# SiLU as Tanh on ScalarE and a product on VectorE in a gated DeltaNet trunk layer

## The diff under test

SiLU of q, k, v and z was one ScalarE instruction in place. Now ScalarE writes tanh(x/2) into the buffer `d_cb`, and VectorE multiplies (tanh + 1) by x into the row. The result is twice the SiLU; the factor is taken up in the norms' constants, in `root` and in the halved output-norm weight. The decays of the next head, 2, 5, 6 and 5 in the last four scan steps, become two in each step; the filling products per scan step and the steps of the q taps change; and the three runs of identity products on TensorE (`keep_busy`) in the start of the kernel go.

```diff
-def keep_busy(pe, out, ident, n):
-    for _ in range(n):
-        pe.matmul(out, ident, ident, start=True, stop=True)
...
-                pool.tensor_scalar(root[:, :], root[:, :], -1.0, None, ALU.mult).then_inc(S["root"], 1)
+                pool.tensor_scalar(root[:, :], root[:, :], -0.5, None, ALU.mult).then_inc(S["root"], 1)
...
-            def silu(h, s):
+            def silu_tanh(h, s):
                 act.wait_ge(S["taps"], order(h, s) + 1)
-                dst = (k2[:, h % 2, :], v2[:, :], q2[:, :])[s]
-                act.activation(dst, dst, ACT.Silu).then_inc(S["silu"], 1)
+                if order(h, s):
+                    act.wait_ge(S["silu"], order(h, s))
+                if s == 0 and h >= 2:
+                    act.wait_ge(S["z2"], h - 1)
+                act.activation(cb_[:, :], (k2[:, h % 2, :], v2[:, :], q2[:, :])[s], ACT.Tanh, scale=0.5
+                               ).then_inc(S["silu_t"], 1)
...
-            def z_silu(h):
+            def z_tanh(h):
+                act.wait_ge(S["osq"], (h + 1) * NT)
                 act.wait_ge(S["proj_out"], (block_of(h, 3) + 1) * NG)
-                z = row_of(h, 3)[:, PAD_L:PAD_L + CONV]
-                act.activation(z, z, ACT.Silu).then_inc(S["z2"], 1)
+                act.activation(cb_[:, :], row_of(h, 3)[:, PAD_L:PAD_L + CONV], ACT.Tanh, scale=0.5).then_inc(S["z_t"], 1)
...
                     if not last:
+                        decays(h + 1, 2 * s)
+                        decays(h + 1, 2 * s + 1)
                         if s == 0:
                             first_tap(h + 1, 2)
                         elif s == 1:
-                            silu(h + 1, 1)
-                        elif s == 4:
-                            silu(h + 1, 2)
+                            silu_tanh(h + 1, 1)
                         elif s == 5:
+                            silu_tanh(h + 1, 2)
+                        elif s == 7:
                             square_q(h + 1)
-                        for n in range(*((0, 0), (0, 2), (2, 7), (7, 13), (13, NI))[max(s - 4, 0)]):
-                            decays(h + 1, n)
...
-            keep_busy(pe, bank[7][:, 0:P], ident, 9)
             pe.wait_ge(S["silu_c"], 1)
...
-            keep_busy(pe, bank[0][:, 0:P], ident, 23)
             pe.wait_ge(S["x_e"], NT)
...
-            keep_busy(pe, bank[5][:, 0:P], ident, 10)
             pe.wait_ge(S["cum_exp"], 4)
...
-                per_step = (2, 2, 2, 2, 1, 1, 1, 1, 1) if not last else (1, 2, 1, 2, 1, 2, 1, 2, 1)
+                per_step = (1, 2, 2, 2, 2, 1, 2, 1, 0) if not last else (1, 2, 1, 2, 1, 2, 1, 2, 1)
...
+            def silu(h, s):
+                dst = (k2[:, h % 2, :], v2[:, :], q2[:, :])[s]
+                dve.wait_ge(S["silu_t"], order(h, s) + 1)
+                dve.scalar_tensor_tensor(out=dst, in0=cb_[:, :], scalar=1.0, in1=dst, op0=ALU.add,
+                                         op1=ALU.mult).then_inc(S["silu"], 1)
...
+            def z_gate(h):
+                z = row_of(h, 3)[:, PAD_L:PAD_L + CONV]
+                dve.wait_ge(S["z_t"], h + 1)
+                dve.scalar_tensor_tensor(out=z, in0=cb_[:, :], scalar=1.0, in1=z, op0=ALU.add, op1=ALU.mult
+                                         ).then_inc(S["z2"], 1)
...
+            silu(0, 0)
             conv(0, 2, range(TAPS))
             softplus(sct[:, :], lu[:, :], lw[:, :], lr[:, :], ll[:, :], lam, -1.0)
...
+            silu(0, 2)
             conv(0, 1, range(TAPS))
...
                 for k in range(B - 1):
                     solve(k)
-                    if not last and k == 12:
+                    if h and k == 10:
+                        z_gate(h - 1)
+                    elif not last and k == 12:
                         low(block_of(h, 2))
...
                 if not last:
                     conv(h + 1, 0, range(1, TAPS))
                     conv(h + 1, 1, range(1, TAPS))
+                    silu(h + 1, 0)
                 for d in range(DIRS):
                     scaled_queries(d)
...
                     if not last:
-                        if s in (1, 2, 3):
-                            conv(h + 1, 2, (s,))
+                        if s == 2:
+                            silu(h + 1, 1)
+                        elif s in (1, 3, 4):
+                            conv(h + 1, 2, ((1, 3, 4).index(s) + 1,))
+                        elif s == 6:
+                            silu(h + 1, 2)
```

More of the change, by code:

```diff
@@ L245, in front_stage @@
         S = {n: sem("d_" + n) for n in (
-            "w_in", "w_hi", "w_lo",  "proj_mm", "proj_out", "clear", "taps", "tap0", "silu", "sq_q", "ssq_mm", "ssq",
+            "w_in", "w_hi", "w_lo",  "proj_mm", "proj_out", "clear", "taps", "tap0", "silu_t", "silu", "sq_q", "ssq_mm", "ssq",
             "kt", "ssk", "kn", "ssk4", "nc", "root", "kk", "u", "bf", "bb", "bin", "uz", "x_set", "sol", "t1", "t2",
@@ L253, in front_stage @@
             "act_th", "gates_raw", "beta", "cum_mm", "cum_exp", "dec_t", "dec_copy", "dec_out", "gl_in0", "gl_in1", "gl_in2", "gl_mm",
-            "gl_copy", "gl_bias", "gl_row", "gl_out", "o0", "osq", "osum", "ro", "kacc", "z2", "ot", "fin", "own", "tap_x", "xtaps")}
+            "gl_copy", "gl_bias", "gl_row", "gl_out", "o0", "osq", "osum", "ro", "kacc", "z_t", "z2", "ot", "fin", "own", "tap_x", "xtaps")}
         S["oa_store"], S["st_store"] = W.sems["oa_store"], W.sems["st_store"]
@@ L693, in _ @@
             high(3)
-            silu(0, 0)
+            silu_tanh(0, 0)
             for g in range(NG):
                 evac(2, g, row_of(-1, 1))
-            silu(0, 2)
+            silu_tanh(0, 2)
             square_q(0)
@@ L702, in _ @@
             act.wait_ge(S["ssq_mm"], 1)
-            silu(0, 1)
+            silu_tanh(0, 1)
             for h in range(H):
@@ L743, in _ @@
                 if h:
-                    z_silu(h - 1)
+                    z_tanh(h - 1)
                 next_key(h, 2)
@@ L794, in _ @@
                 if not last:
-                    silu(h + 1, 0)
+                    silu_tanh(h + 1, 0)
                 back_out(2, 0)
@@ L836, in _ @@
             branch_sums(H - 1)
-            z_silu(H - 1)
+            z_tanh(H - 1)
             branch_scale(H - 1)
@@ L1200, in _ @@
                     dve.tensor_scalar(R.par[:, B_SCALE:B_SCALE + KT], R.par[:, B_SCALE:B_SCALE + KT], 1.0, None, ALU.add)
-                    link(dve.tensor_scalar(R.par[:, PB_GATE:PB_GATE + 16], R.par[:, PB_GATE:PB_GATE + 16], 0.5, None,
+                    link(dve.tensor_scalar(R.par[:, PB_GATE:PB_GATE + 17], R.par[:, PB_GATE:PB_GATE + 17], 0.5, None,
                                            ALU.mult))
@@ L1290, in _ @@
                 dve.wait_ge(S["ssq_mm"], h + 1)
-                dve.tensor_scalar(ssq[:, h % 2, :], bank[5][:, 0:NT], P * EPS, P * EPS * EPS, ALU.mult,
+                dve.tensor_scalar(ssq[:, h % 2, :], bank[5][:, 0:NT], P * EPS, P * EPS * 4 * EPS, ALU.mult,
                                   ALU.add).then_inc(S["ssq"], 1)
                 dve.wait_ge(S["ssk"], (h + 1) * NT)
-                dve.tensor_scalar(ssk4[:, :], ssk[:, :], EPS, None, ALU.add).then_inc(S["ssk4"], 1)
+                dve.tensor_scalar(ssk4[:, :], ssk[:, :], 4 * EPS, None, ALU.add).then_inc(S["ssk4"], 1)
                 dve.wait_ge(S["ssk4"], h + 1)
@@ L1303, in _ @@
                 dve.wait_ge(S["nc"], (h + 1) * DIRS)
+                if h == 0:
+                    silu(0, 1)
                 for g in range(NG):
@@ L1418, in _ @@
             norms(H - 1)
+            z_gate(H - 1)
             for g in range(NG):
```

## The program it belongs to

```python
def gdn_branch(qkv, z, gate_cols, p, s_f, s_b):
    qkv = jax.nn.silu(dwconv_centred(qkv, p['conv_a_w'], p['conv_a_b']))
    q, k, v = jnp.split(qkv, [D_QK, 2 * D_QK], axis=-1)
    q = l2norm(heads(q, DK_A))
    k = l2norm(heads(k, DK_A))
    v = heads(v, DV_A)
    ...
    o_f, sf_new = delta_rule_chunked(q, k, v, g_f, bet_f, s_f)
    o_b, sb_new = delta_rule_chunked(flip(q), flip(k), flip(v), flip(g_b), flip(bet_b), s_b)
    o = rmsnorm(o_f + flip(o_b), p['onorm_a_w'])
    return o * jax.nn.silu(z), sf_new, sb_new
```

## Where the time went without the edit

| | |
|---|---|
| time, median of 3 runs | 1642.51 us (1642.41 to 1644.35) |
| the profiled execution: its time / span of the core | 1642.41 us / 1640.6 us |
| PE busy | 1591.3 us (97%) |
| VectorE (DVE) busy | 1001.6 us (61%) |
| ScalarE (ACT) busy | 805.4 us (49%) |
| GpSimd (POOL) busy | 348.2 us (21%) |
| ACT table loads before the decays, in 100 to 1000 us | 8, mean 1283 ns |
| ACT table loads before the SiLU of z, in 100 to 1000 us | 7, mean 1283 ns |
| granted TensorE clock, 50 to 55 us / 55 to 60 us / 60 to 65 us | 0.79 / 0.53 / 1.00 |

### One profiled run, no edit

One profiled execution on the slowest core, in us unless ns is written; L12 is line 12 of the kernel. 1 busy time (PEld: TensorE's weight loads), 2 busy tenths in 40 slices (PEclk: granted clock), 3 DMA queues, 4 the chain that ended last, 5 costly groups with the idle time before them and its releaser, 6 DMA issues. The chain is left out here.

```text
span 1640.6 us, 25151 instructions
## 1 busy us (share of the span) xinstructions
PE 1591.3 (97%) x9994; PEld 1512.5 (92%) x9994; DVE 1001.6 (61%) x1729; ACT 805.4 (49%) x1655; POOL 348.2 (21%) x272
## 2 busy tenths in 40 slices
PE   8989999999999999999999999999999999999997
PEld 3789999999999999999969999999999999999886
DVE  2647869597786959778664475663574641244444
ACT  4336474655748465564724764566466630221211
POOL 1122322121232212122211222221221211143110
PEclk9999999999999999999999999999999999999999
DMA  9121112012221201212240121212122262344123
GB/s 322 54 61 27 72 30 95 21 41 71 57 72 30 96 20 41 72 57 71 69 137 17 47 77 51 79 55 74 53 75 60 75 199 74 102 153 136 54 77 128
DMA packets 115855, 127.27 MB, mean 78 GB/s; under 512 B 6461, under 2 KB 97430, under 8 KB 115738
## 3 DMA queue, kind: packets, MB, share of 16 engines
q1 hardware_dynamic: 115594, 125.60, 23.8%
q10 hardware_dynamic: 144, 0.07, 0.0%
HBM read 105.56 MB, written 20.09 MB: 77 GB/s over the span
## 5 line engine op out<-in xcount | busy, mean ns | idle before, releaser
L124 PE MATMUL mb<-h_hi,w_hi 128*128 128x384 f32 x1088 | 365.3, 336 | 6.8 <-PEq L156 3.4
L125 PE MATMUL mb<-h_lo,w_hi 128*128 128x384 f32 x1088 | 364.7, 335 | 0.0
L126 PE MATMUL mb<-h_hi,w_lo 128*128 128x384 f32 x1088 | 364.5, 335 | 0.0
L124 PE MATMUL db<-h_hi,w_hi 128*128 128x384 f32 x808 | 283.6, 351 | 4.9 <-ACT padded_rows L668 2.2
L126 PE MATMUL db<-h_hi,w_lo 128*128 128x384 f32 x808 | 271.4, 336 | 0.0
L125 PE MATMUL db<-h_lo,w_hi 128*128 128x384 f32 x808 | 271.4, 336 | 0.0
L1665 POOL TENSOR_TENSOR w_lo<-w,w_hi 128x1024 fp32r<-128x1024 f32 x47 | 126.9, 2702 | 475.2 <-ACT w_hi L1692 475.2
L124 PEld LDWEIGHTS mb<-h_hi,w_hi 128*128 128x128 f32 x1088 | 205.1, 188 | 8.3 <-issue 4.7
L125 PEld LDWEIGHTS mb<-h_lo,w_hi 128*128 128x128 f32 x1088 | 205.1, 189 | 0.0
L126 PEld LDWEIGHTS mb<-h_hi,w_lo 128*128 128x128 f32 x1088 | 205.1, 189 | 0.0
L124 PEld LDWEIGHTS db<-h_hi,w_hi 128*128 128x128 f32 x808 | 152.9, 189 | 5.8 <-ACT d_kq L663 2.6
(11 more groups left out here) (303 smaller groups left out, 2955.8 us busy)
## 6 DMA issues: line engine op xcount, KB each, us to landing
w<-in_w_in SPq DMA_DIRECT2D x48, 512.0 KB, 4.0
d_dt<-decay_rows SPq DMA_DIRECT2D x16, 576.0 KB, 5.5
d_qg<-decay_rows SPq DMA_DIRECT2D x16, 512.0 KB, 7.6
w<-in_w_gate SPq DMA_DIRECT2D x16, 512.0 KB, 3.9
branch_a<-d_kq SPq DMA_DIRECT2D x8, 576.0 KB, 3.2
branch_b<-l_z SPq DMA_DIRECT2D x8, 576.0 KB, 2.8
merge_gates_b<-l_gates SPq DMA_DIRECT2D x8, 576.0 KB, 5.2
m_in<-merge_gates_b SPq DMA_DIRECT2D x8, 576.0 KB, 3.8
```

The source lines that it names most:

```text
L124: pe.matmul(out, hi, rhi, start=(k == 0), stop=False)
L125: pe.matmul(out, hi, rlo, start=False, stop=False)
L126: return pe.matmul(out, lo, rhi, start=False, stop=(last and stop))
```

## Forecast, written ahead of the run

The prediction took TensorE to bound the front stage, with VectorE setting scan steps that hold a long operation of its own. Terms 7.7 + 2.8 - 2 gave +8.5 us, or 1651 us, range 1640 to 1658 us.

## Timing with the edit

Run time went up by 0.82%.

The changed kernel takes 1655.6 us (1653.77 to 1660.47) against 1642.46 us before: a ratio of 1.0082, 95% interval 1.0059 to 1.0105, or +13.1 us. The profiled execution has a span of 1653.6 us, 13.0 us more.

What follows compares the result with a forecast made beforehand.

Steps and rivals of the forecast that it cites:

- The scan step: Nine chunk steps ending each head: VectorE's new long operations less a wait that goes, +1.1 us a head, +7.7 over seven.
- the k product: VectorE's key product: it falls into a wait for the decay rows and should be free.
- two more steps become long: In each head's scan five steps instead of three have a long VectorE operation: +2 x 0.73 = 1.46 us a head.
- a wait of 0.36 us: In each head's scan, the wait behind the decays and the table load was to go, 0.36 us.
- the moved filling products: Filling matmuls in the scan move between steps but keep their number, so they were counted as nothing.
- The z step: Triangular solve: z product adds about 1.4 us, 1.0 hidden, about 0.4 us a head showing, +2.8 us over seven heads.
- The step on the start: Kernel start without identity products: TensorE starts sooner but at the low clock, -2 us; nothing for the other two runs.

## Looking back

### Why the forecast of a slower kernel held, and which step of it failed

The change was forecast to make the kernel 8.5 us slower, by VectorE's new operations in each head; it became 13.1 us slower (1642.46 to 1655.6 us).

**Main cause.** VectorE's program is in order and each scan step runs through it several times, so a long operation between these links delays TensorE's next product, however idle VectorE is on average (63%). The change gave it two more such operations a scan, the products of v and q, 1.35 us each. With both cut to one column the kernel took 1648.75 instead of 1655.6 us, and a head 95.95 instead of 96.97 us: 1.0 us in each of seven scans, about 7 us of the 13.1. ScalarE's relief (18 table loads of 1283 ns, 23.1 us) bought the end of one wait in each scan. The scan step with that wait took 3.50 us before and takes 2.87 us with the two products cut short, and the new places of the taps and filling products, and the k product, took as much back.

The Trainium skill (ScalarE: Activation LUTs, Table sets) says that exp and tanh share a set, so that one load serves both. The trace agrees: the loads fall from 37 to 19, and none is left between 99 and 944 us, where the heads lie. Of the 25.2 us that ScalarE is busy less, 23.1 us are these loads; what they are worth must be read from who waits for ScalarE.

**The scan step came out by luck.** I said that two more steps become long, at 0.73 us each, that a wait of 0.36 us goes, and that the moved filling products cost nothing: +1.1 us a head. In the fourth head the scan went from 29.15 to 30.26 us, +1.11, but none of the three terms had its size. The two products cost 1.0 us and not 1.46, as the trace with both cut to one column shows: about 0.8 us for q and only 0.26 us for v. The v product stands in a step with two groups of filling products (three projection products each), which takes 3.50 us without any long operation; my 0.73 us came from steps with one group, which take about 2.87 us. So most of the v product hides behind TensorE's own work. The end of the wait was worth 0.63 us and not 0.36 (3.50 to 2.87 us). And what I put at nothing was about 0.7 us: with the products cut short the scan takes 29.25 us, 0.1 us more than before, although the wait is gone. That 0.7 us is the filling products, the taps and the k product together; no run parts them.

**The z step held, with one head too many.** I said that 1.0 us of the z product hides behind TensorE's own products and 0.4 us a head shows. In the fourth head the stretch up to the product behind the solve grew by 0.41 us, and another 0.15 us came before the scan; in the other undisturbed heads the two together are 0.45 to 0.5 us. It shows in six heads, not seven: in the last head TensorE waits for DMA in that stretch, and it grew by nothing (50.83 to 50.60 us). The z part alone, put into the kernel before, measured +3.8 us (2.1 to 5.4), against my 2.8.

**The step on the start failed.** I counted -2 us for the removed identity products and nothing elsewhere at the start. The first projection did start earlier, by 2.6 us, but at half clock, and by 111 us the lead was 1.2 us. Then a term that I had put at nothing took it back: the product of the first q stands on VectorE ahead of the first head and takes 1.98 us, and ScalarE's square of q, which the head's first products read, waits 2.05 us for it. With only the q, k and v part changed and the identity products kept, that head began 1.55 us late. So the first head began 0.8 us later instead of 2 us earlier. TensorE now idles 4.94 us in front of it, and the granted clock is 0.50 for the next 5 us (1.2 of 2.4 GHz), so that a group of products takes 3.97 us instead of 2.14. This cost little: from there to the first product behind the solve the first head took 51.96 us instead of 51.79. With only the identity products taken out of the kernel before, it measured +1.6 us, interval -0.3 to +3.8: at best next to nothing gained, but the sign stays open.

**What I had not in the sum.** In the profiled execution two of the heads are 1.3 us longer than their neighbours, because the clock falls in the middle of them, together 2.6 us. In the tail the low stretch at its beginning is shorter than before (a granted clock of 0.97 from 895 to 945 us, against 0.93 from 880 to 930 us), and the rest from the eighth head on is 1.3 us shorter. So the span's +13.0 us are about 7.8 in seven scans, 3.1 in the stretches from the heads' starts to their scans, 2.6 in low clock, 0.8 at the start and -1.3 at the end.

**Still open.** Whether these falls of the clock belong to the change. Such a fall shows in two heads of the changed kernel's profile, in two of the kernel with only the z part, and in one each of the kernel with only the q, k and v part and of the one with the short products; it shows in none of the kernel before or of the one that only lacks the identity products. With one profile of each that can be chance. The mean granted clocks of all executions overlap too: 0.988 to 0.991 in the changed kernel's five, 0.989 to 0.995 in 23 of the kernel before.

The parts don't simply add either. A head grew by 0.5 us with the z part alone and by 1.5 us with the q, k and v part alone, but by 1.6 to 1.7 us with both, because with z still in Silu a table load falls into the scan and TensorE waits 0.79 us behind it. Both together remove that load. In the times (+3.8, +10.8 and +13.1 us) the intervals are too wide to show it.

### What to carry to other kernels

Work that moves to an engine in a dependent chain costs, at each place, its length less the slack there, whatever the busy shares say. Here an operation of 1.35 us cost about 0.8 us in a step where TensorE had little else to do and 0.26 us in one with more filling work, and one of 1.36 us became about 0.5 us behind the solve. So take the price of a step from a step with the same filling work, and when a sum comes out right, check its terms: here three wrong ones made +1.1 us. Products that only keep TensorE busy can be worth what they cost, so judge a start by when the next stage begins, and not by the idle time or by the first product alone: here a lead of 2.6 us became a delay of 0.8 us.

### What the runs showed of the hardware

The k product, of the same shape as those of v and q, takes 2.35 us instead of 1.35 where it overlaps GpSimd's select (timelines of VectorE and GpSimd after):

```profile
482.47 2.35 DVE L1153 SCALAR_TENSOR_TENSOR d_k<-d_cb,d_k 128x1155 f32<-128x1155 f32 x1
...
479.71 3.90 POOL L461 TENSOR_SCALAR_AFFINE_SELECT d_dt<-d_dt 128x1152 f32<-128x1152 f32 x2 [6.76 <-DMA d_dt<-decay_rows]
```

The overlap lasts until 483.61 us, 1.14 us, and the product is 1.00 us longer. The Trainium skill (SBUF — State Buffer, SBUF: two separate sides) says that a VectorE operation with two SBUF inputs and a GpSimd operation that reads SBUF take a port pair in turns, the later one waiting wholly; these numbers agree with it to about 0.1 us. I had counted this product as free, since it falls into a wait for a DMA. It was so where the z product doesn't stand ahead of it: the scan's first step takes 3.73 us in the first head and 3.72 us with z left in Silu, but 3.96 us in the fourth head of the changed kernel, so there the two together cost 0.2 us more.

The clock can fall while TensorE is never idle by the profile. In the stretch from 375 to 385 us TensorE is busy all 10.00 us, and the clock is 0.83. In all four kernels that show such a head, the slow rows begin within half a microsecond behind the first run of 36 narrow matmuls (32 columns) behind the solve, and the same rows run at full clock in other heads (TensorE after):

```profile
376.20 0.34 PE L126 MATMUL db<-h_hi,w_lo 128*128 128x384 f32 x1
376.37 3.17 PE L1037 MATMUL db<-d_w,d_u 128*96 128x32 f32 x36
379.38 0.50 PE L124 MATMUL db<-h_hi,w_hi 128*128 128x384 f32 x1
379.68 0.53 PE L125 MATMUL db<-h_lo,w_hi 128*128 128x384 f32 x1
```
